# One product of 512 columns in place of two of 256, in the three full FFNs of an encoder trunk

## The edit

The high and the low half of the tokens now lie in one buffer, `[P, 2, KD, T]`, so that one product of `whi` can take both, with 512 columns: columns 0 to 255 of the bank get high by high, columns 256 to 511 high by low. The product of `wlo` goes on top of columns 0 to 255. The two halves of the bank are added when it is read: in the up projection ScalarE copies the second half out (`ACT.Copy`) and VectorE adds the first half to it; in the down projection VectorE adds the second half to x in an operation of its own. The two halves of a are added before r is applied, and r is applied a second time behind Silu in place of to b. The core of the diff, ScalarE, VectorE and TensorE in this order:

```diff
-            uhi = sb("uhi", [P, KD, T], F32R, at=s_u)
-            ulo = sb("ulo", [P, KD, T], F32R, at=s_u)
-            hhi = sb("hhi", [P, KD, T], F32R, at=s_u)
-            hlo = sb("hlo", [P, KD, T], F32R, at=s_u)
+            both_near = sb("both_near", [P, 2, KD, T], F32R, at=s_u)
+            both_far = sb("both_far", [P, 2, KD, T], F32R, at=s_u)
+        uhi, ulo = both_near[:, 0, :, :], both_near[:, 1, :, :]
+        hhi, hlo = both_far[:, 0, :, :], both_far[:, 1, :, :]
...
                         if i == 0:
                             split(s4, 0)
-                        act.wait_ge(fa_ready, PI + 1)
-                        a_.activation(fa[:, j, w], fa[:, j, w], ACT.Silu).then_inc(silu_ready, 1)
+                        act.wait_ge(slab_done, (s4 + i // 2) * 4 + 2 * j + 1 + RING)
+                        need(act, h_ready, PI - 1)
+                        a_.activation(fa[:, j, w], bank[2 * j][:, T:2 * T], ACT.Copy).then_inc(act_step, 1)
+                        act.wait_ge(fa_step, stepped(N, part, p0 + i) + 2)
+                        a_.activation(fa[:, j, w], fa[:, j, w], ACT.Silu).then_inc(act_step, 1)
                         split(s4 + i // 2, 2 * j + 1)
+                        act.wait_ge(slab_done, (s4 + i // 2) * 4 + 2 * j + 2 + RING)
+                        need(act, hlo_ready, PI - 1)
+                        a_.activation(fb[:, j, w], bank[2 * j + 1][:, T:2 * T], ACT.Copy).then_inc(act_step, 1)
                         act.wait_ge(h_ready, PI + 1)
                         a_.activation(h[0][:, i, w], fb[:, j, w], ACT.Copy).then_inc(hhi_ready, 1)
...
                     dve.wait_ge(x_done, x_base + k + 1)
                     v_.scalar_tensor_tensor(out=x[:, k, w], in0=bank[b0 + k % 2][:, w], scalar=0.5,
-                                            in1=x[:, k, w], op0=ALU.mult, op1=ALU.add).then_inc(x_done, 1)
+                                            in1=x[:, k, w], op0=ALU.mult, op1=ALU.add).then_inc(fa_step if joined else x_done, 1)
+                    if joined:
+                        dve.wait_ge(fa_step, stepped(N - 1, len(PARTS) - 1, FT) + k + 1)
+                        v_.scalar_tensor_tensor(out=x[:, k, w], in0=bank[b0 + k % 2][:, T:2 * T], scalar=0.5,
+                                                in1=x[:, k, w], op0=ALU.mult, op1=ALU.add).then_inc(x_done, 1)
...
                         need(dve, h_ready, PI - 1)
-                        v_.tensor_tensor(fa[:, j, w], bank[2 * j][:, w], rbc[:, w], ALU.mult).then_inc(fa_ready, 1)
+                        dve.wait_ge(act_step, 3 * PI + 1)
+                        v_.tensor_tensor(fa[:, j, w], bank[2 * j][:, 0:T], fa[:, j, w], ALU.add).then_inc(fa_step, 1)
                         split(s4 + i // 2, 2 * j)
+                        dve.wait_ge(fa_step, stepped(N, part, p0 + i) + 1)
+                        v_.tensor_tensor(fa[:, j, w], fa[:, j, w], rbc[:, w], ALU.mult).then_inc(fa_step, 1)
                         if i:
                             low_part(i - 1)
                         dve.wait_ge(slab_done, s + 2 + RING)
                         need(dve, hlo_ready, PI - 1)
-                        v_.tensor_tensor(fb[:, j, w], bank[2 * j + 1][:, w], rbc[:, w], ALU.mult).then_inc(ab_free, 1)
+                        dve.wait_ge(act_step, 3 * PI + 2)
+                        v_.tensor_tensor(fa[:, j, w], fa[:, j, w], rbc[:, w], ALU.mult).then_inc(fa_step, 1)
+                        dve.wait_ge(act_step, 3 * PI + 3)
+                        v_.tensor_tensor(fb[:, j, w], bank[2 * j + 1][:, 0:T], fb[:, j, w], ALU.add).then_inc(ab_free, 1)
                         dve.wait_ge(ab_free, PI + 3)
-                        dve.wait_ge(silu_ready, PI + 1)
+                        dve.wait_ge(fa_step, stepped(N, part, p0 + i) + 3)
                         v_.tensor_tensor(fb[:, j, w], fa[:, j, w], fb[:, j, w], ALU.mult).then_inc(h_ready, 1)
                         split(s4 + i // 2, 2 * j + 1)
...
                         dve.wait_ge(x_done, xb + part * KD - KD + m + 1)
                         v_.scalar_tensor_tensor(out=x[:, m, w], in0=bank[4 + m % 2][:, w], scalar=0.5,
+                                                in1=x[:, m, w], op0=ALU.mult, op1=ALU.add).then_inc(fa_step, 1)
+                        dve.wait_ge(fa_step, stepped(N, part, p0 + n) + m + 1)
+                        v_.scalar_tensor_tensor(out=x[:, m, w], in0=bank[4 + m % 2][:, T:2 * T], scalar=0.5,
                                                 in1=x[:, m, w], op0=ALU.mult, op1=ALU.add).then_inc(x_done, 1)
...
+            def joined(out, slot, k0, nk, both, w, start, stop, at=0):
+
+                for k in range(nk):
+                    cols = slice((k0 + k) * P, (k0 + k + 1) * P)
+                    t_.matmul(out[:, :], whi[:, slot, cols], both[:, :, at + k, w], start=start and k == 0, stop=False)
+                    ins = t_.matmul(out[:, w], wlo[:, slot, cols], both[:, 0, at + k, w], start=False, stop=stop and k == nk - 1)
+                return ins
+
+            def joined_slab(s, q, out, both, w, nk=8):
+
+                pe.wait_ge(*low_at(s))
+                joined(out, q, 0, nk, both, w, True, True).then_inc(slab_done, 1)
+
+            def first_joined(s, q, out, both, w, ready, n, nk=KD):
+
+                for k in range(nk):
+                    pe.wait_ge(ready, n + k + 1)
+                    if k == 0:
+                        pe.wait_ge(*low_at(s))
+                    ins = joined(out, q, k, 1, both, w, k == 0, k == nk - 1, k)
+                ins.then_inc(slab_done, 1)
+
...
                         pe.wait_ge(ab_free, PI + 1)
-                        slab(s + 2 * i, 2 * j, bank[2 * j], uh, ul_, w)
-                        slab(s + 2 * i + 1, 2 * j + 1, bank[2 * j + 1], uh, ul_, w)
+                        joined_slab(s + 2 * i, 2 * j, bank[2 * j], u_, w)
+                        joined_slab(s + 2 * i + 1, 2 * j + 1, bank[2 * j + 1], u_, w)
...
                         if m == 0:
-                            first_slab(s, 0, bank[4], hh, hl, w, hlo_ready, L * (2 * FT) + (f * FT + p0), nk=n)
+                            first_joined(s, 0, bank[4], h_, w, hlo_ready, L * (2 * FT) + (f * FT + p0), nk=n)
                         else:
-                            slab(s + m, m % RING, bank[4 + m % 2], hh, hl, w, nk=n)
+                            joined_slab(s + m, m % RING, bank[4 + m % 2], h_, w, nk=n)
```

More of the change, by code:

```diff
@@ L265, in first_of, with both_of @@
             return far if L % 2 else near
+        def both_of(pair):
+            return both_near if pair is near else both_far
         def second_of(L):
@@ L297, in trunk @@
             sem(n) for n in "sq_ready sq_added stat_mm lnr r_ready nt_ready nhi_ready u_ready a_read nm_hi nm_lo raw_out tgs_ready gate_mul".split())
-        ab_free, fa_ready, silu_ready, h_ready, hhi_ready, hlo_ready = (
-            sem(n) for n in "ab_free fa_ready silu_ready h_ready hhi_ready hlo_ready".split())
+        ab_free, fa_step, act_step, h_ready, hhi_ready, hlo_ready = (
+            sem(n) for n in "ab_free fa_step act_step h_ready hhi_ready hlo_ready".split())
         wd_in, wd_hi_ready, wd_lo_ready, dt_ps, dt_dve, dt_act, dtr_ps, dtr_ev, rt_ps, q_hi, q_ready, d_hi, d_lo = (
@@ L398, in trunk, with stepped @@
         CD = [(c, d) for d in range(2) for c in range(2)]
+        def stepped(N, part, pairs):
+            return (N // 3 * 2 + N % 3 // 2) * (3 * FT + KD * len(PARTS)) + part * KD + 3 * pairs
         def need(engine, semaphore, n):
@@ L1263, in _, with update_x @@
             dve.wait_ge(prm2_ready, 1)
-            def update_x(s4, b0, x_base, N):
+            def update_x(s4, b0, x_base, N, joined=False):
                 if N % 3 == 1:
@@ L1336, in ffn @@
                     if part == len(PARTS) - 1:
-                        update_x(s4, 4, xb + part * KD - KD, N + 1)
+                        update_x(s4, 4, xb + part * KD - KD, N + 1, joined=True)
                         break
@@ L1801, in ffn @@
                 w = cols_of(N)
-                uh, ul_ = operand_of(N)
-                hh, hl = second_of(L) if f == 0 else first_of(L)
+                u_ = both_of(operand_of(N))
+                h_ = both_of(second_of(L) if f == 0 else first_of(L))
                 for part, (p0, n) in enumerate(PARTS):
@@ L1808, in ffn @@
                         if PI % FT == 0:
-                            first_slab(s, 0, bank[0], uh, ul_, w, u_ready, N * KD)
+                            first_joined(s, 0, bank[0], u_, w, u_ready, N * KD)
                             if N == 0:
                                 pe.wait_ge(*low_at(s + 1))
-                                three(bank[1], 1, 0, KD - 2, uh, ul_, w, True, False)
+                                joined(bank[1], 1, 0, KD - 2, u_, w, True, False)
                                 stats(0)
-                                three(bank[1], 1, KD - 2, 2, uh, ul_, w, False, True, KD - 2).then_inc(slab_done, 1)
```

(7 more changed lines are left out.)

## What the kernel has to compute

```python
def _swiglu(x, w_up, w_down):
    a, b = jnp.split(x @ w_up, 2, axis=-1)
    return (jax.nn.silu(a) * b) @ w_down

for i in range(DEPTH):
    x = x + 0.5 * _swiglu(_rms_norm(x, ffn1_norm[i]), ffn1_w_up[i], ffn1_w_down[i])
    ...
    x = x + 0.5 * _swiglu(_rms_norm(x, ffn2_norm[i]), ffn2_w_up[i], ffn2_w_down[i])
```

## Where the time went without the edit

| | |
|---|---|
| time, median of 3 runs | 1411.43 us (1411.31 to 1412.21) |
| time of the profiled execution | 1412.37 us |
| span of its slowest core | 1410.6 us |
| TensorE (PE) busy | 1318.4 us, 93% |
| TensorE weight loads (PEld) busy | 1143.3 us, 81% |
| VectorE (DVE) busy | 914.7 us, 65% |
| ScalarE (ACT) busy | 702.1 us, 50% |
| GpSimd (POOL) busy | 55.2 us, 4% |
| mean granted TensorE clock | 0.988 on that core |

### One profiled run, no edit

The page is one execution under the profiler, slowest core; times in us unless marked ns, Lnnn a source line. Parts: engine busy times, 40 slices in busy tenths (PEclk is TensorE's granted clock), DMA queues, the critical chain, the costliest instruction groups (busy, mean ns, idle before and its releaser), DMA issues.

```text
span 1410.6 us, 24330 instructions; the slowest of 8 cores (1401.3 to 1410.6 us)
## 1 busy us (share of the span) xinstructions
PE 1318.4 (93%) x9430; PEld 1143.3 (81%) x9430; DVE 914.7 (65%) x1825; ACT 702.1 (50%) x1228; POOL 55.2 (4%) x104
## 2 busy tenths in 40 slices
PE   3999999899999999999999999999999999998776
PEld 3999998799888899999999999999844788543222
DVE  3766578899999997776665776566741498810110
ACT  3644357577677764655443564444512466632101
POOL 2102300100000000000000000000001000000000
PEclk9999999999999999999999999999999999998999
DMA  8897855565665567666766587675778954599996
GB/s 214 235 242 220 214 149 153 146 159 142 153 163 141 149 154 205 160 169 169 191 179 181 149 226 192 174 192 158 213 216 254 240 165 122 167 302 290 275 293 208
DMA packets 409337, 272.47 MB, mean 193 GB/s; under 512 B 11247, under 2 KB 377911, under 8 KB 409223
## 3 DMA queue, kind: packets, MB, share of 16 engines
q1 hardware_dynamic: 401664, 257.20, 67.0%
q0 software_dynamic: 4864, 12.68, 2.8%
q10 hardware_dynamic: 2695, 1.04, 0.3%
HBM read 264.00 MB, written 6.88 MB: 192 GB/s over the span
## 4 chain that ended last, share of the span: by engine, by line
PE 48%; DVE 9%; DMA 6%; ACT 5%; issue 3%; SPq 1%; ACTq 0%; DVEq 0%
PE bank L1741 32%; PE bank L2046 5%; DMA wtail<-in_ffn_w_up 3%; PE bank L1946 3%; PE bank L2044 3%; DMA wtail<-in_ffn_w_down 3%; DVE bc L1444 3%; DVE wlo L1244 2%; PE bank L2057 2%; DVE cacc L1427 2%; ACT whi L710 1%; ACT L701 1%; DVE M L1465 1%; SPq L569 1%; PE bank L1977 0%
## 5 line engine op out<-in xcount | busy, mean ns | idle before, releaser
L1244 DVE TENSOR_TENSOR wlo<-wraw,whi 128x1024 fp32r<-128x1024 f32 x297 | 362.1, 1220 | 53.7 <-ACT whi L710 53.7
L1741 PE MATMUL bank<-uhi,whi 128*128 128x256 f32 x1280 | 371.8, 290 | 8.8 <-DVE ulo L1718 2.6
L710 ACT ACTIVATE whi<-wraw 128x1024 fp32r<-128x1024 f32 x297 | 312.0, 1051 | 116.4 <-PE bank L1741 108.4
L1741 PE MATMUL bank<-ulo,whi 128*128 128x256 f32 x1280 | 364.1, 284 | 0.0
L1741 PE MATMUL bank<-uhi,wlo 128*128 128x256 f32 x1280 | 363.8, 284 | 0.0
L1741 PE MATMUL bank<-hhi,whi 128*128 128x256 f32 x1008 | 286.9, 285 | 2.3 <-DVE hlo L1315 0.7
L1741 PE MATMUL bank<-hlo,whi 128*128 128x256 f32 x1008 | 285.2, 283 | 0.0
L1741 PE MATMUL bank<-hhi,wlo 128*128 128x256 f32 x1008 | 285.2, 283 | 0.0
L1741 PEld LDWEIGHTS bank<-uhi,whi 128*128 128x128 f32 x1280 | 247.3, 193 | 14.8 <-issue 3.6
L1741 PEld LDWEIGHTS bank<-ulo,whi 128*128 128x128 f32 x1280 | 247.6, 193 | 1.0
L1741 PEld LDWEIGHTS bank<-uhi,wlo 128*128 128x128 f32 x1280 | 247.4, 193 | 0.0
(11 more groups left out here) (305 smaller groups left out, 1459.4 us busy)
## 6 DMA issues: line engine op xcount, KB each, us to landing
wraw<-in_ffn_w_up SPq DMA_DIRECT2D x132, 512.0 KB, 5.8
wraw<-in_w_in SPq DMA_DIRECT2D x80, 512.0 KB, 6.9
wtail<-in_w_in SPq DMA_DIRECT2D x80, 512.0 KB, 5.7
wraw<-in_ffn_w_down SPq DMA_DIRECT2D x48, 512.0 KB, 5.0
wtail<-in_ffn_w_up SPq DMA_DIRECT2D x88, 256.0 KB, 7.9
wtail<-in_ffn_w_down SPq DMA_DIRECT2D x22, 512.0 KB, 13.9
wraw<-in_ffn_w_down SPq DMA_DIRECT2D x24, 384.0 KB, 3.5
wraw<-in_ssd_w_out SPq DMA_DIRECT2D x16, 512.0 KB, 5.8
```

The source lines that it names most:

```text
L710: a_.activation(whi[:, t % RING, :], wraw[:, t % RAWS, :], ACT.Copy).then_inc(hi_ready, 1)
L1244: v_.tensor_tensor(wlo[:, t % RING, :], wraw[:, t % RAWS, :], f32(whi[:, t % RING, :]), ALU.subtract).then_inc(lo_ready, 1)
L1741: ins = t_.matmul(out[:, 0:w.stop - w.start], a[:, slot, cols], b[:, at + k, w], start=start and k == 0 and a is whi and b is hi, stop=sto ...
```

## Expected

It expected a ScalarE-VectorE ring of about 6.3 us per up pair to exceed the 5.76 us of TensorE, which set the pace before. Sum: 1411 + 40 + 4 + 10 - 3 + 8 = 1470 us, range 1440 to 1492.

## Measured

Change in run time: +5.2%.

The changed kernel takes 1485.8 us (lowest 1482.2) where the kernel before, run beside it, takes 1412.1 us: a ratio of 1.0522, 95% interval 1.0506 to 1.0539, or 74 us more. Medians here are of all executions of a kernel; a ratio leaves out those in which the cores of one half of the chip ran at a lower granted clock.

The account below looks back on a forecast made before the run.

Parts of the forecast that it names:

- A joined product saves about 7 ns a k-step, 11 us at most: TensorE in the three FFNs: one 512-column product for two of 256 saves about 7 ns in each of 1584 k-steps.
- The ring takes about 6.3 us: Up pairs: operations passed between ScalarE and VectorE form a closed chain of about 6.3 us, where TensorE needs 5.76.
- 66 pairs at 0.6 us, 40 us: Up pairs: the chain's lag of 0.6 us a pair lands where down products wait for the last pair, 40 us.
- A longer tail of the last pair, 0.5 us at nine places, 4 us: End of each up part: the last pair's longer tail adds 0.5 us at nine places, 4 us.
- The prediction's 44 us: Up parts: the lag of 40 us over 66 pairs and the last pairs' longer tail of 4 us.
- The last down parts, 10 us: Last down part of each FFN: VectorE works without gaps, and 24 more additions of 0.42 us add 10 us.
- The other down parts give back 3 us: Down parts other than each FFN's last: they take 3 us less.
- the clock costs 8 as a guess: Waits of several us may lower the granted clock while TensorE is idle: 8 us, put down as a guess.
- The side on which it would have been faster: Operations overlap, ring stays under 5.7 us, lag never lands, 7 ns a k-step remain: about 1402 us; faster had 0.08.

## Afterwards

### Why the prediction was right, and where its sum was too small

The forecast was 1470 us (1440 to 1492) with slower as by far the likeliest; measured were 1485.8, 74 us more than before in place of 58. The main cause is the one it named. In the up projections the work comes in 66 pairs, a column block of a and one of b, and ScalarE and VectorE hand each pair to and fro. The added operations, in the order in which the program has them, close a ring of waits between the two engines that takes 6.28 us a pair, where TensorE needs 5.65. Shown by exchange alone: with VectorE's weight split of 1.22 us moved behind the product with r, and every operation kept, a pair took 5.65 us and the kernel 1425.2; with one more operation moved into the ring a pair took 6.62 us and the kernel 1510.5. Point by point:

- *A joined product saves about 7 ns a k-step, 11 us at most.* Right: a k-step took 0.353 us in place of 0.360. The gain could not show, since TensorE no longer set the pace. A section of the Trainium skill, "Back-to-back issue gap" in "TensorE: Matmul & The Clock Gate", puts the distance of two products, taken in isolation, at columns over 2.4 GHz and 2.5 ns, and in a sustained stream with weight loads at about 131 ns for 512 columns: an estimate by the first is 216 ns for 512 columns and 218 for twice 256. The trace, a stream with loads, has 233 ns and 240: with the first the direction agrees, columns and not products; the 131 ns it does not bear out, and the measurement decides.
- *The ring takes about 6.3 us.* Right: 6.28 us. The Trainium skill, "PSUM — Partial Sum Buffer", section "Engine vs sequencer instructions", says that the queues of ScalarE and VectorE are strictly first in, first out; the trace agrees, as an operation that merely stands between two links of the ring adds its full pitch (0.34 us for the one moved in).
- *66 pairs at 0.6 us, 40 us, which land where the down products wait for the last pair.* The mechanism right, the term mis-sized. The up pairs come in parts of 8, 8 and 6, each followed by its share of the down projection. A ring counts from one pair to the next, 57 times, and at 6.28 - 5.76 = 0.52 us: 30 us. TensorE's waits at the nine passages from an up part to its down part were 34.2 us.
- *A longer tail of the last pair, 0.5 us at nine places, 4 us.* The second and third parts grew by 4.4 and 3.3 us, of which 3.6 and 2.6 are the ring: what is left is about 0.7 us each, 7 us at the nine places.
- *Not in the sum:* the first part of each FFN grew by 7.9 us, 3.5 more than the second. Ahead of it the norm has to be finished, so that the pairs start late. Before, they caught up, because ScalarE and VectorE were faster than TensorE: in the third FFN the first two steps from Silu to Silu took 3.00 and 4.51 us and the others 5.76, which made 4.0 us good. After, every step took the ring's 6.28. A lag that used to be made good stayed: 3 x 3.5 = 10 us. The up parts grew by 47 us, of which 30 are the ring; the 7 and the 10 are what is left over, and so their sum is no check. The prediction's 44 us for the same came near partly by luck: the ring was put too high by 10 us, and the lost catching-up was left out.
- *The last down parts, 10 us.* They grew by 12. With the joined products in the down parts alone they grew by 10, and a step of VectorE by 0.46 us (2.65 in place of 2.19).
- *The other down parts give back 3 us, and the clock costs 8 as a guess.* Together that is +5; measured were +11. With the long waits gone these parts took 21.0 to 21.4 us, against 21.3 before: 0.6 us were given back in all, and not 3, as the second addition to x ends each part about 0.45 us later. With the waits they took 22.4 to 23.7. At each of the nine passages the granted clock fell to 0.50 (1.2 GHz), for 44 us in all on one core by the records of the clock; at the first it fell while TensorE stood idle for 3.1 us. Taking the down parts of the kernel with the split moved away as a measure, the clock costs 12 us there, and 2 in the last parts. The time follows the fall on all eight cores: with about 3.4 us at the lower clock such a part took 22.3 to 22.9 us (34 parts), with about 6.8 us 23.3 to 24.1 (14 parts), and in the kernel with the split moved, without a fall, 21.0 to 21.4 (all 48). The clock was not changed by itself; that it makes this difference rests on this agreement.

The side on which it would have been faster needed a ring under 5.7 us. Its 1402 us (1411 - 11 is 1400) left out the 10 us that the prediction itself put on the last down parts. The ring came under 5.7 us in the run with the split moved: beyond the first parts the pairs kept TensorE's pace, and still the kernel was not faster. 7 ns a k-step is little beside one more addition in a stage where VectorE has no idle time, and a ring of 5.29 us still took away the catching-up in the first parts. With the joined products in the up pairs alone, and the split moved, the FFNs took 570.3 us against 569.3 before.

### What to carry to other kernels

Before an operation is added to an engine with time to spare, follow one unit of work through the program's order on both engines that hand it to and fro, and add up what stands between the links: a long operation that serves something else, such as a weight split here, counts in full. A ring longer than the main engine's step costs its excess on every step (here 0.52 us, 57 times), and it also takes away the slack with which a late start was made good. A ring just under that step still takes away most of this slack. Then exchange before you remove: 60 of the 74 us hung on two neighbouring statements.

### What the runs showed of the hardware that was not expected

The cost of a product of two fp32r operands follows its columns closely: 0.120 us for 256 columns and 0.233 to 0.240 for 512, with a load of weights ahead of each in either case. Halving the loads of the high weights, together with the number of products, bought 2% of a k-step (0.353 us in place of 0.360), so the loads were nearly hidden before. ScalarE reads 256 columns out of PSUM in 0.36 us in the ring and 0.38 to 0.39 where TensorE keeps its pace, against 0.42 for the same size in the SBUF (the copies of the bank's second half against Silu and the copy that makes the high half).
